# Modulation vectors of a decoder layer: four early pieces for the first two, two more summed beside the projections, the rest in single quarters

**Profiler page.** How to read it: one execution, slowest core, us unless ns; L and a number is a source line. 1 busy time by engine, 2 the same in 40 slices (tenths; PEclk the granted TensorE clock), 3 DMA queues, 4 the chain that set the end, 5 groups by cost and what they waited for, 6 DMA issues and landing times.

```text
span 1751.5 us, 20017 instructions
## 1 busy us (share of the span) xinstructions
PE 1545.3 (88%) x6670; PEld 1198.1 (68%) x6670; DVE 1407.5 (80%) x1051; ACT 988.4 (56%) x777; POOL 655.5 (37%) x311
## 2 busy tenths in 40 slices
PE   2499878679638999999999999999999999999981
PEld 1345544344437888888888888888888888888861
DVE  3412556666557999999999999999999999999983
ACT  1032221230026777777777777777777777777751
POOL 1000000010022455545554455545554455545552
PEclk7599888889759999999999999999999999999996
DMA  8901222422428899999999999999999999999963
GB/s 220 328 7 48 96 96 96 147 62 101 168 107 298 331 378 365 361 376 384 363 376 372 386 386 368 360 374 381 366 369 362 386 377 366 363 379 380 372 230 120
DMA packets 117766, 499.44 MB, mean 285 GB/s; under 512 B 12350, under 2 KB 31978, under 8 KB 83888
## 3 DMA queue, kind: packets, MB, share of 16 engines
q1 hardware_dynamic: 105772, 468.41, 68.7%
q0 software_dynamic: 10304, 28.33, 6.7%
q10 hardware_dynamic: 1668, 2.43, 1.0%
HBM read 481.82 MB, written 26.48 MB: 290 GB/s over the span
## 4 chain that ended last, share of the span: by engine, by line
PE 83%; DVE 8%; DMA 3%; ACT 2%; issue 2%; POOL 1%; POOLq 0%; SPq 0%; DVEq 0%; ACTq 0%
PE PS L677 41%; PE PS L689 20%; PE PS L481 4%; PE PS L635 3%; PE PS L487 2%; DMA MB<-in_w_mod 2%; PE PS L534 2%; PE PS L668 2%; PE PS L696 2%; PE PS L710 2%; DVE GT L980 1%; PE PS L576 1%; PE PS L546 1%; PE PS L703 1%; DVE WL L1233 1%
## 5 line engine op out<-in xcount | busy, mean ns | idle before, releaser
L1233 DVE TENSOR_TENSOR WL<-RINGB,WH 128x2048 fp32r<-128x2048 f32 x396 | 995.4, 2551 | 56.8 <-ACT WH L886 52.4
L886 ACT ACTIVATE WH<-RINGB 128x2048 fp32r<-128x2048 f32 x396 | 756.0, 1918 | 308.3 <-PE PS L677 208.9
L677 PE MATMUL PS<-WH,XH 128*128 128x512 f32 x1056 | 416.1, 394 | 7.9 <-DVE XL L1252 7.9
L677 PE MATMUL PS<-WL,XH 128*128 128x512 f32 x1056 | 413.1, 391 | 0.0
L677 PE MATMUL PS<-WH,XL 128*128 128x512 f32 x1056 | 412.4, 391 | 0.0
L1390 POOL TENSOR_TENSOR UC<-UC,GC 128x1024 f32<-128x1024 f32 x33 | 144.5, 4379 | 473.3 <-DVE UC L1242 473.3
L677 PEld LDWEIGHTS PS<-WH,XH 128*128 128x128 f32 x1056 | 199.4, 189 | 48.9 <-issue 5.8
L677 PEld LDWEIGHTS PS<-WL,XH 128*128 128x128 f32 x1056 | 199.2, 189 | 42.3
L677 PEld LDWEIGHTS PS<-WH,XL 128*128 128x128 f32 x1056 | 199.4, 189 | 40.7
L689 PE MATMUL PS<-WH,AH 128*128 128x512 f32 x528 | 209.3, 396 | 5.9 <-DVE AL L1247 5.9
L689 PE MATMUL PS<-WH,AL 128*128 128x512 f32 x528 | 206.5, 391 | 0.0
(11 more groups left out here) (247 smaller groups left out, 1559.6 us busy)
## 6 DMA issues: line engine op xcount, KB each, us to landing
RINGB<-in_w_gate_up SPq DMA_DIRECT2D x264, 1024.0 KB, 9.4
RINGB<-in_w_down SPq DMA_DIRECT2D x132, 1024.0 KB, 9.9
MB<-in_w_mod SPq DMA_DIRECT2D x16, 1024.0 KB, 5.2
WIN<-in_w_in SPq DMA_DIRECT2D x3, 3072.0 KB, 28.2
MB<-in_w_mod SPq DMA_DIRECT2D x4, 2048.0 KB, 21.5
WOUT<-in_w_out SPq DMA_DIRECT2D x1, 4096.0 KB, 12.4
acc<-ZERO POOLq DMA_DIRECT2D x1, 2560.0 KB, 18.2
band_dram<-BANDS ACTq DMA_DIRECT2D x1, 2304.0 KB
```

The source lines that it names most:

```text
L677: mm = pe.matmul(PS[:, 2 + g, :], xs[:, k, :], ws[:, b, g * 512:(g + 1) * 512], start=(k == 0 and n == 0), stop=False, skip_group_check=True)
L886: act.activation(WH[:, b, :], RINGB[:, slot, :], ACT.Copy).then_inc(hi_done, 1)
L1233: v.tensor_tensor(WL[:, b, :], RINGB[:, slot, :], WH[:, b, :].bitcast(F32), ALU.subtract).then_inc(lo_done, 1)
```

**Old kernel.**

| what | value |
|---|---|
| median of 3 runs | 1754.85 us (1752.81 to 1754.91) |
| the profiled execution | 1753.17 us |
| its span | 1751.5 us |
| busy: PE, PEld | 1545.3 us (88%), 1198.1 us (68%) |
| busy: DVE, ACT, POOL | 1407.5 us (80%), 988.4 us (56%), 655.5 us (37%) |
| mean granted clock of TensorE | 0.936 |
| moved by DMA | 499.44 MB, mean 285 GB/s |

**Reference program.**

```python
c_act = jax.nn.silu(c)
mod = (c_act @ w_mod[l] + b_mod[l])[:, None, :]
sh1, sc1, gt1, sh2, sc2, gt2 = jnp.split(mod, 6, axis=-1)
h = rms_norm(x, g_norm_mix[l]) * (1.0 + sc1) + sh1
x = x + gt1 * token_mixer(h, ...)
h = rms_norm(x, g_norm_ffn[l]) * (1.0 + sc2) + sh2
x = x + gt2 * moe_ffn(h, ...)
```

**Modification.** The first two vectors are loaded as four chunks of 2 MB, each with its own buffer and semaphore, so that none waits for sums. A chunk is now half of the rows and all 1024 columns, in rows of 4 KB: four sums of 128x1024 per chunk (`add_cols`), the first of them a plain product, so that no zeroed buffer and no bias row is needed; the two biases are loaded as columns instead and added when SH1 and G1 are made. c has a semaphore of its own, and the order of issue is c, chunk, chunk, x, chunk, chunk. VectorE sums the first two chunks ahead of the norm of x and the other two behind it.

gt1 and sc2 are loaded as eight pieces of 1 MB (two rows of 4 KB per partition, six buffers) between and behind the pieces of w_in, and summed with two 128x1024 instructions each (`add_rows`): six pieces ahead of the keep of the third job, two ahead of that of the fourth. Units 3 to 10 sum one quarter each (sh2, gt2) in place of two. The band is written 16 times per head in place of 128, and read back in eight loads of 16 partitions.

In the expert loop ScalarE applies Silu in place of Sigmoid, which gives gate times sigmoid times 1.702; GpSimd's product of up and gate is gone; and AH and AL carry the factor 1/1.702.

```diff
-        MB = at("MB", 96, [P, 2, C, 512])
+        MBC = [at(f"MBC{n}", 96 + 16 * n, [P, C // 2, D]) for n in range(4)]
+        MBR = [at(f"MBR{n}", kb, [P, 2, D]) for n, kb in enumerate((0, 8, 96, 104, 112, 120))]
...
-            sp.dma_start(cT, col8(c[0])).then_inc(c_in, 16)
+            sp.dma_start(cT, col8(c[0])).then_inc(c_first, 16)
+
+            def mod_chunk(n):
+                sp.dma_start(MBC[n][:], wmod_v[SUMS[n // 2][0], n % 2]).then_inc(mod_in[n], 16)
+
+            mod_chunk(0)
+            mod_chunk(1)
+            sp.dma_start(X[:], x_v).then_inc(x_in, 16)
+            mod_chunk(2)
+            mod_chunk(3)
             sp.dma_start(gmixc, col8(g_mix[0])).then_inc(c_in, 16)
-            sp.dma_start(X[:], x_v).then_inc(x_in, 16)
-
+            for v, bias in ((0, BSH), (1, BSC)):
+                sp.dma_start(bias, col8(b_mod[0][v * D:(v + 1) * D])).then_inc(c_in, 16)
             sp.wait_ge(zeroed, 1)
-            for v, buf in SUMS:
+            for v, buf in SUMS[2:]:
                 sp.dma_start(buf[0:1, :], bmod_v[v]).then_inc(mod_bias, 16)
...
+            load_w_in(0)
+            sp.wait_ge(xn_ready, NT)
+            early_rows(0)
+            early_rows(1)
+            sp.wait_ge(mod_used, 2)
+            for n in range(2, 6):
+                early_rows(n)
+            load_w_in(1)
+            load_w_in(2)
+            for n in (6, 7):
+                sp.wait_ge(mod_used, 4 + n - 5)
+                early_rows(n)
...
-            sp.dma_start(BT[:], bass.AP(band_dram.tensor, P - 1, [[BAND - 1, P], [P * BAND, 12], [1, 256]])).then_inc(band_in, 16)
+            for p0 in range(0, P, COPIES):
+                sp.dma_start(BT[p0:p0 + COPIES], bass.AP(band_dram.tensor, P - 1 - p0, [[BAND - 1, COPIES], [COPIES * BAND, 12], [1, 256]])
+                             ).then_inc(band_in, 16)
...
-            act.dma_start(band_dram, BANDS[:].unsqueeze(1).broadcast_to([12, P, BAND])).then_inc(band_out, 16)
+            act.dma_start(band_dram, BANDS[:].unsqueeze(1).broadcast_to([12, COPIES, BAND])).then_inc(band_out, 16)
...
-                act.activation(SG[:], GC[:], ACT.Sigmoid, scale=ALPHA).then_inc(sig_ready, 1)
+                act.activation(SG[:], GC[:], ACT.Silu, scale=ALPHA).then_inc(sig_ready, 1)
...
-                act.activation(AH[:].rearrange("p j m -> p (j m)"), PSF[:, 0:D], ACT.Copy).then_inc(ah_ready, 1)
+                act.activation(AH[:].rearrange("p j m -> p (j m)"), PSF[:, 0:D], ACT.Copy, scale=1.0 / ALPHA
+                               ).then_inc(ah_ready, 1)
...
+            def add_cols(n):
+                buf = SUMS[n // 2][1]
+                v.wait_ge(mod_in[n], 16)
+                for j in range(C // 2):
+                    kk = n % 2 * (C // 2) + j
+                    if kk == 0:
+                        last = v.tensor_scalar(buf[:], MBC[n][:, j, :], cS[:, 0:1], None, ALU.mult)
+                    else:
+                        last = v.scalar_tensor_tensor(out=buf[:], in0=MBC[n][:, j, :], scalar=cS[:, kk:kk + 1],
+                                                      in1=buf[:], op0=ALU.mult, op1=ALU.add)
...
+            def add_rows(n):
+                buf = SUMS[2 + n // 4][1]
+                v.wait_ge(early_in[n % 6], 16 * (n // 6 + 1))
+                v.wait_ge(mod_bias, 16 * len(ROWS))
+                for j in range(2):
+                    kk = n % 4 * 2 + j
+                    last = v.scalar_tensor_tensor(out=buf[:], in0=MBR[n % 6][:, j, :], scalar=cS[:, kk:kk + 1],
+                                                  in1=buf[:], op0=ALU.mult, op1=ALU.add)
...
-            for n in range(4):
-                add_chunk(n)
+            v.wait_ge(c_silu, 1)
+            add_cols(0)
+            add_cols(1)
+            rows_normed(1, 1, 2, X, XN)
+            add_cols(2)
+            add_cols(3)
...
-            v.tensor_copy(SH1, PS[:, 7, C:2 * C])
-            step(v.scalar_tensor_tensor(out=G1, in0=PS[:, 7, 0:C], scalar=1.0, in1=gmixc, op0=ALU.add, op1=ALU.mult))
+            v.wait_ge(c_in, 48)
+            v.tensor_tensor(SH1, PS[:, 7, C:2 * C], BSH, ALU.add)
+            step(v.scalar_tensor_tensor(out=G1, in0=PS[:, 7, 0:C], scalar=1.0, in1=BSC, op0=ALU.add, op1=ALU.add))
+            step(v.tensor_tensor(G1, G1, gmixc, ALU.mult))
...
-            for job in FIRST_JOBS:
-                keep(job)
+            for n in range(6):
+                add_rows(n)
+            keep(FIRST_JOBS[2])
+            add_rows(6)
+            add_rows(7)
+            keep(FIRST_JOBS[3])
...
                 if 3 <= u < 11:
-                    add_chunk(4 + 2 * (u - 3))
-                    add_chunk(5 + 2 * (u - 3))
+                    add_chunk(12 + u - 3)
...
-            for _, buf in SUMS:
+            for _, buf in SUMS[2:]:
                 last = g.memset(buf[:], 0.0)
...
                 g.wait_ge(up_ready, n)
-                g.wait_ge(gate_ready, n)
-                g.tensor_tensor(UC[:], UC[:], GC[:], ALU.mult).then_inc(gated_up, 1)
-                g.wait_ge(gated_up, n)
                 g.wait_ge(sig_ready, n)
                 g.tensor_tensor(UC[:], UC[:], SG[:], ALU.mult).then_inc(act_ready, 1)
```

More of the change, by code:

```diff
@@ L51 @@
 BAND = 384
+COPIES = 16
 SB_Q, SB_K, SB_V, SW_Q, SW_K, SW_V, MB_Q, MB_K, MB_V, IN_W = 0, 256, 512, 768, 1280, 1408, 1536, 1792, 2048, 2304
@@ L99, in build @@
           w_gate_up, b_gate_up, w_down, b_down, g_final, onehot, masks, out):
-    band_dram = nc.dram_tensor("band_dram", (12, P, BAND), F32, kind="Internal").ap()
+    band_dram = nc.dram_tensor("band_dram", (12, COPIES, BAND), F32, kind="Internal").ap()
     h2_dram = nc.dram_tensor("h2_dram", (T, D), F32, kind="Internal").ap()
@@ L230, in build @@
         cT, cS, gmixc, ggrc = (small(C) for _ in range(4))
-        G1, SH1 = small(C), small(C)
+        G1, SH1, BSC, BSH = small(C), small(C), small(C), small(C)
         ss, rs = small(4), small(4)
@@ L248, in build @@
         wout_in, wr_in, bias_in, misc_in = sem("wout_in"), sem("wr_in"), sem("bias_in"), sem("misc_in")
-        mod_in, row_in = [sem("mod_in0"), sem("mod_in1")], [sem("row_in0"), sem("row_in1")]
+        mod_in, early_in, row_in = [sem(f"mod_in{n}") for n in range(4)], [sem(f"early_in{n}") for n in range(6)], [sem("row_in0"), sem("row_in1")]
         ones_kept = sem("ones_kept")
@@ L291, in build @@
         out_v = out[0].rearrange("(t p) d -> p t d", p=P)
-        wmod_v = w_mod[0].rearrange("(p k) (v h n) -> v h p k n", p=P, v=6, h=2)
+        wmod_v = w_mod[0].rearrange("(p h k) (v n) -> v h p k n", p=P, h=2, v=6)
+        wrows_v = w_mod[0].rearrange("(p h k) (v n) -> v h p k n", p=P, h=4, v=6)
         wquarter_v = w_mod[0].rearrange("(p k) (v q n) -> v q p k n", p=P, v=6, q=4)
@@ L377, in _ @@
             sp.wait_ge(proj_done, JOBS.index(("qk", 3)) + 1)
-            for n in range(16):
+            for n in range(8):
                 if n >= 2:
-                    sp.wait_ge(mod_used, 4 + n - 1)
-                sp.dma_start(MB2[:, n % 2], wquarter_v[SUMS[2 + n // 4][0], n % 4]).then_inc(row_in[n % 2], 16)
+                    sp.wait_ge(mod_used, 12 + n - 1)
+                sp.dma_start(MB2[:, n % 2], wquarter_v[SUMS[4 + n // 4][0], n % 4]).then_inc(row_in[n % 2], 16)
             sp.wait_ge(proj_done, len(JOBS))
@@ L762, in _ @@
             act.dma_start(BANDM[:], masks).then_inc(band_in, 16)
-            act.wait_ge(c_in, 32)
+            act.wait_ge(c_first, 16)
             act.activation(sg, cT, ACT.Sigmoid).then_inc(roots, 1)
@@ L965, in rows_normed @@
                     v.tensor_scalar(dst[:, t, :], src[:, t, :], rs[:, t:t + 1], None, ALU.mult).then_inc(xn_ready, 1)
-            rows_normed(1, 1, 2, X, XN)
+            def add_cols(n):
[8 more added lines that the diff above has]
+                                                      in1=buf[:], op0=ALU.mult, op1=ALU.add)
+                    if j < C // 2 - 1:
+                        step(last)
+                last.then_inc(mod_used, 1)
+                v.wait_ge(mod_used, n + 1)
+                if n % 2:
+                    v.sem_inc(summed, 1)
@@ new lines, in add_rows @@
+            def add_rows(n):
[6 more added lines that the diff above has]
+                                                  in1=buf[:], op0=ALU.mult, op1=ALU.add)
+                    if j < 1:
+                        step(last)
+                last.then_inc(mod_used, 1)
+                v.wait_ge(mod_used, 4 + n + 1)
+                if n % 4 == 3:
+                    v.sem_inc(summed, 1)
@@ L969, in add_chunk @@
             def add_chunk(n):
-                m = n - 4
-                vec, part, width = (n // 2, n % 2, 512) if n < 4 else (2 + m // 4, m % 4, 256)
+                m = n - 12
+                vec, part, width = 4 + m // 4, m % 4, 256
                 buf = SUMS[vec][1][:, part * width:(part + 1) * width]
-                w = (MB if n < 4 else MB2)[:, n % 2]
```

(11 more changed lines are left out.)

15 lines of the change are left out of this document (5 added, 10 removed).

**Effect.** Change in run time: -3.5%.

The changed kernel takes 1692.93 us, the median of 4 runs (1687.58 to 1695.59), against 1753.96 us for the kernel before on the same chip: ratio 0.9648, 95% interval 0.9623 to 0.9674. The forecast was 1698.2. The profiled execution took 1692.15 us with a span of 1690.4, 61.1 us less span than before.

The account below looks back on a forecast made before the run. TensorE was taken to bound the expert loop, so only the first 345 us could pay. Head 24.5 + waits 20.2 + clock 10.3 = 55.0; 1753.2 - 55.0 = 1698.2 us, range 1687 to 1717.

Parts of the forecast that it names:

- Head: Start to first projection: faster chunk loads and sums bring the first projection to 50.4 us, a gain of 24.5 us.
- the bound of 26: Upper bound on the gain before the first projection, said to follow from the two load rates: 21.5 to 26 us.
- The band: Band written in 16 copies, 0.29 MB for 2.3: gain already counted in the 5.7 us per chunk, nothing added.
- Late pieces: gt1 and sc2 pieces beside the first projections: eighth summed at 80.3, just under 80.4; cost nothing, far end 14 us.
- (b): Rival: early pieces come late and hold the fourth keep, typically 3 to 10 us, 1704 us; chance 0.15.
- Units' waits: Units 3 to 10: eight sums fewer each shorten five TensorE waits for MT by 20.2 us in all.
- Clock: TensorE behind the five waits: 17.8 us lost at low clock, 7.5 still lost after, so 10.3 us back.
- the far end of 17.8: Behind the five waits: the best case, in which all 17.8 us lost to the low clock come back.
- (a): Rival: the clock behind the five waits does not come back, 1708.5 us; chance 0.17.
- Loop: Expert loop: the edits gain nothing because TensorE is busy throughout; at best 2 us in the last tile.
- (c): Rival: ScalarE loads two tables per expert tile, 84.7 us at most, slower at 1783 us; chance 0.02.
- (e): Rival: VectorE bounded the expert loop, so 2.2 us less a tile, 73 us, 1625 us; chance 0.02.

Follow-up runs that it names:

- the early keep: Changed kernel with the fourth job's keep moved ahead of the last two early pieces' sums: 1688.32 us, and 1694.21 us when run again.
- the last version: The early keep with the eight sh2 and gt2 quarters moved: two in units 4, 6, 7, one in 8 and 10; 1687.48 us, ratio 0.9618.

**Why the prediction was right, and which terms were off.**

The mechanism stood: head, waits and clock gave the gain and the loop none. By its own steps, forecast against the profiled execution:

- **Head, 24.5 against 26.1.** x landed at 19.6 where 20.5 was worked out, since the queue carried 419 GB/s, 5.0 us a chunk and not 5.7. From the start of the eight sums to their end took 10.0 us where 10.6 was priced (the first, a plain product, took 0.75 and not 1.29). The last step, 10.3 + 0.2, was 10.5. The result lies just past the bound of 26. The two rates that the bounds are said to come from, 6.6 and 5.4 us a chunk, give 22.7 and 25.1 in the same sum, and not 21.5 and 26. "The band: its gain is already in the 5.7 us per chunk" missed the second way in which the band bears on the head, its gate ahead of HT; it did no harm to the number.
- **Late pieces, 0 against -2.4.** This is the step that missed. The margin was 0.1 us; the eighth piece landed at 78.4 and not 77.6. The rate held up to 71 us, above the 387 assumed, and fell to 152 from 72 to 82, when a small load of single elements and the read-backs of 16 partitions share the queue: bytes alone do not price that stretch. Which of these loads brakes it was not tried apart. The fourth keep was 1.9 us late, so by the test named the case (b) came true in its mechanism, beside a forecast that held otherwise. Its price of 3 to 10 us left the clock out: the start slipped by 2.4 us, and with the slow scores behind it the piece cost 7.4 in this execution, of which the times bear out between nothing and 4.
- **Units' waits, 20.2 against 21.1.** The five fell from 28.8 to 8.6 us, which is the 20.2 forecast; the remaining 0.9 is the balance of small waits elsewhere. Those that stay are 0.9 to 2.5 us against the 1 to 2.5 named.
- **Clock, 10.3 against 14.0.** This term was mis-sized, and its parts more than its sum, so that its nearness is partly luck. It took 1.5 us to be lost behind each of the five waits that stay, from one row: 3.00 us at the low level in unit 6, behind "a wait of 2.5 us". Behind four of them nothing was lost, so that the five gave back (38.1 - 3.3) / 2 = 17.4, next to the far end of 17.8. (38.1 is the count over whole stretches behind the five; the forecast's was 35.5.) Against this the late piece, which the forecast had not, took (10.0 - 0) / 2 = 5.0 at the first scores; dips elsewhere gave 1.7. The second execution of the same kernel got back 226.0 - 215.3 = 10.7, with 13.2 us low at the scores and one more dip. Case (a), nothing back, is excluded: 20.3 and 26.8 us, not over 30. The Trainium skill (TensorE: Matmul & The Clock Gate, HAM oscillation) describes a kernel in which each burst begins cold because a wait stands ahead of it. Here that holds behind every wait of 2.6 us and more listed above, and not behind the hand-overs of 0.9, nearly all of which lost nothing.
  That row was a thin base. In the kernel before, the wait of 2.51 us is for a GpSimd result, the matmuls right behind it run at the full clock, and the low stretch begins at 260.2, behind a hand-over of 0.88:

```profile
254.63 2.34 PE L576 MATMUL PS<-UA,V 128*64 128x512 f32 x8 [2.51 <-POOL UA L1322]
257.85 2.39 PE L534 MATMUL PS<-QKT 64*128 64x128 f32 x8 [0.88 <-DVE MT L1095]
```

  After the change the same place has a wait of 2.31 us and no fall:

```profile
220.32 2.34 PE L597 MATMUL PS<-UA,V 128*64 128x512 f32 x8 [2.31 <-POOL UA L1387]
```

- **Loop, 0 (at best 2) against 2.0** in the profiled execution. The loop alone showed -0.8 us with an interval that holds nothing, so I claim none of it. One table load, a tile of 35.82, VectorE at 32.63 against the 32.4 forecast: (c) and (e) are excluded.

Sum: 26.1 - 2.4 + 35.1 + 2.3 = 61.1 of span, against 55.0. The excess is 1.6 (head) - 2.4 (late piece) + 0.9 (waits) + 3.7 (clock) + 2.3 (behind the units) = 6.1, and a part of the late piece's harm is hidden in the clock's row: with its 5.0 the piece cost 7.4 in this execution (the early keep's profiled execution is 5.1 shorter, with one more dip elsewhere).

The parts are not independent: the band is worth 15 us on the kernel before, where it slows a chunk's load, and 18 in the change, where it stands ahead of HT.

**What to carry to other kernels.**

Price a wait on TensorE with the fall of the clock behind it, read from stretches at either level, and don't expect a shorter wait to cost less in proportion: here waits of 2.5 to 4.2 us lost nearly as much clock as those of 4.3 to 6.1, in one execution of each, and those of 0.9 to 2.5 went either way, in the changed kernel mostly without a fall. Work that is taken out of some units should come first from those that wait for it; moving the rest into those that don't, together with the early keep, was worth another 6 us, 3.6 of it seen as waits that the move took away. A load that lands within a microsecond of its use needs the price of the very stretch in which it lands, small loads included, and a buffer that overlaps the source of a store makes that store a gate.

**What the runs showed of the hardware that was not expected.**

- The core moved 419 GB/s with the chunks in rows of 4 KB and 416 with w_in and the early pieces; the stretch of the kernel before that is mostly w_in had 387. What makes that difference no run here tells. From 72 to 82 us, with single-element and 16-partition loads among the pieces, it moved 152 GB/s at a DMA share of 1.10: the engines were as busy as ever.
- A store of 2.3 MB out of 12 partitions took 37.76 us, about 62 GB/s, beside the last chunk, w_in and the first early pieces.
- Low-clock time came in stretches of about 3.4 us or of 5.6 to 13, and its amount differs between executions of one kernel (20.3 and 26.8 us) whose waits for MT agree within 0.6 us each. That is most of what tells the two profiled executions apart (4.7 us of span, 3.3 of it TensorE's busy time in the units).
- With further VectorE sums under a projection and TensorE's idle time unchanged, the median rose by 5 us and the traced execution had 11 to 17 us more at the low clock than the two of the change; in the last version three units with as many sums show no more of it than the early keep alone. The cause is open.
